# The low part of the weights: ScalarE and an adding GpSimd transfer instead of VectorE's subtraction

## The chip, the cores and the metric

The kernel runs on one core of a Trainium2 chip. The metric is the device time of one execution in microseconds; the median of the two runs of the kernel before is 2105.31 us (2105.11 to 2105.51).

## The reference

One layer on a sequence of 512 tokens with model width 2048, in float32. With DEPTH = 1 only the mixer of kind 0 runs, a gated short convolution, followed by a squared-ReLU MLP:

```
h = rmsnorm(x, mix_norm)
b_gate, c_gate, v = split(h @ conv_w_in, 3)        # 2048 -> 3 * 2048
u = c_gate * v
y = causal depthwise convolution of u, width 3
x = x + (b_gate * y) @ conv_w_out                  # 2048 -> 2048
a = relu(rmsnorm(x, mlp_norm) @ mlp_w1)            # 2048 -> 8192
x = x + (a * a) @ mlp_w2                           # 8192 -> 2048
```

## The kernel before, in words

Activations lie transposed: features on the 128 partitions, the 512 tokens along the free dimension. All weights are one stream of 48 blocks of 2048 x 512 (`NB` = 48): 12 for `conv_w_in` (in the order c, v, b for each quarter), 4 for `conv_w_out`, and 32 for the MLP, where four blocks of `mlp_w1` alternate with four of `mlp_w2`. A block is walked in 16 steps (`KT` = 16) of one 128 x 512 weight tile each, 256 KB in float32, so there are 48 x 16 = 768 steps.

TensorE takes float32r operands. To keep float32 accuracy each weight tile and each activation tile is split into a high part (rounded to float32r) and a low part (what the rounding left out), and a step multiplies low weights by high activations, high by low, and high by high, for each of four column groups of 128: 12 matmuls of 512 columns, in the order given in `tile_products` (L393 to L400). Blocks alternate between the two halves of PSUM's eight banks.

A step's weights go through four hands:

- SyncE loads 1 MB (four tiles, `GRAN` = 4) from HBM into one of two slots of `w_raw` (L137 to L144). It waits until the low parts of the slot's former four tiles are written (`w_lo_ready`, L143).
- ScalarE copies a tile from `w_raw` into `w_hi`, rounding it (`split_hi`, L158 to L167). `w_hi` and `w_lo` are rings of four tiles (`RING` = 4), so step k waits until TensorE has finished step k - 4 (`w_used`, L165).
- VectorE waits for `w_hi_ready` and writes `w_lo` = `w_raw` - `w_hi` (`split_lo`, L224 to L227).
- TensorE waits for `w_lo_ready` (L404) and runs the 12 matmuls; the last of them releases the ring slot through `w_used`.

Between the subtractions VectorE does the other elementwise work: it empties the banks of the block before (`take_c`, `take_v`, `take_b`, `take_up`, `take_resid`), splits the results for the next matrix (`split_z`), writes the low parts of the normed activations (`h_part`), and adds the squares for the norms. `block_step` (L303 to L311) fixes the order by hand: 16 subtractions of the next block, with the four takes behind steps 4, 7, 10 and 13 (`TAKE_AT`).

ScalarE writes the high parts of the activations (`h_part`, L169), squares them (`square_part`, L173), and takes the root of the variance (`root_of`, L182). In block 0 its order for each step is: high part of the activation, high part of the weights, up to two squares; the root stands behind step 13. TensorE sums the squares with a matmul against ones behind step 11 of block 0 and of block 16 (`total`, L418 to L421).

The first four weight tiles come in transfers of 256 KB, interleaved with the first four tiles of x (L130 to L132); the rest of x and the second group of weights are queued behind them. GpSimd does one memset at the start (L154) and nothing else. The queue of each engine is in program order.

Of the kernel before, what the change touches and what calls it, by code (L numbers as in the profile page):

```python
# [25 lines left out]
F32 = mybir.dt.float32  # L26
F32R = mybir.dt.float32r
ALU = mybir.AluOpType
# [16 lines left out]
def conv_mlp_layer(nc, xt, weights, cols_dram, outt, FF):  # L45
# [13 lines left out]
    with ExitStack() as ctx:  # L59
# [3 lines left out]
        def sem(name):  # L63
            return ctx.enter_context(nc.semaphore(name))
# [21 lines left out]
        first_in = [sem(f"first_in{k}") for k in range(GRAN)]  # L86
        raw_in = [sem(f"raw_in{i}") for i in range(NRAW)]
        w_hi_ready = sem("w_hi_ready")
        w_lo_ready = sem("w_lo_ready")
        w_used = sem("w_used")  # L90
        last_tile = sem("last_tile")
        bank_free = sem("bank_free")
# [26 lines left out]
        @block.sync  # L119
        def _(sp):  # L120
            def load_x(k, n):
                s = x_in[X_PARTS.index((k, n))]
                sp.dma_start(resid[:, k:k + n, :], xt_v[:, k:k + n, :]).then_inc(s, 16)

            def load_weights(g, slot):
                sp.dma_start(w_raw[:, slot, :, :],
                             weights[bass.ds(g, 1)].rearrange("a p k n -> p (a k) n")).then_inc(raw_in[slot], 16)


            for k in range(GRAN):  # L130
                load_x(k, 1)
                sp.dma_start(w_raw[:, 0, k, :], weights[0, :, k, :]).then_inc(first_in[k], 16)  # L132
            load_x(*X_PARTS[GRAN])
            load_weights(1, 1)
            for part in X_PARTS[GRAN + 1:]:
                load_x(*part)
            with sp.Fori(1, NG * NB // NRAW) as turn:  # L137
                for slot in range(NRAW):
                    g = NRAW * turn + slot
                    tile = weights[bass.ds(g, 1)].rearrange("a p k n -> p (a k) n")  # L140
                    tile = bass.AP(tile.tensor, sp.snap(tile.offset), tile.ap)

                    sp.wait_ge(w_lo_ready, GRAN * NRAW * turn + GRAN * (slot + 1 - NRAW))  # L143
                    sp.dma_start(w_raw[:, slot, :, :], tile).then_inc(raw_in[slot], 16)  # L144


            for kk in range(DT):
                sp.wait_ge(bank_free, NT * (NB - NQ) + kk + 1)
                sp.dma_start(outt_v[:, kk, :], resid[:, kk, :]).then_inc(stored, 16)
            sp.wait_ge(stored, 16 * DT)  # L150

        @block.gpsimd
        def _(pool):
            nc.gpsimd.memset(ones[:], 1.0).then_inc(ones_ready, 1)  # L154

        @block.scalar
        def _(act):
            def split_hi(b, k, first=False):  # L158
                if first and k < GRAN:
                    act.wait_ge(first_in[k], 16)  # L160
                elif k % GRAN == 0:
                    slot = k // GRAN % NRAW
                    act.wait_ge(raw_in[slot], 16 * (b * (NG // NRAW) + (k // (GRAN * NRAW) + (slot > 0))))
                if not first or k >= RING:
                    act.wait_ge(w_used, KT * b + k + 1 - RING)  # L165
                nc.scalar.activation(w_hi[:, k % RING, :], w_raw[:, k // GRAN % NRAW, k % GRAN, :],  # L166
                                     ACT.Copy).then_inc(w_hi_ready, 1)  # L167

            def h_part(kk, gain):  # L169
                nc.scalar.activation(h_hi[:, kk, :], resid[:, kk, :], ACT.Copy,  # L170
                                     scale=cols[:, gain + kk:gain + kk + 1]).then_inc(h_hi_ready, 1)

            def square_part(kk, norm):  # L173
                if kk == 0:
                    o = square_sum
                else:
                    o = square
                    if kk > 1:
                        act.wait_ge(square_added, (DT - 1) * norm + kk - 1)
                nc.scalar.activation(o, resid[:, kk, :], ACT.Square).then_inc(squared, 1)  # L180

            def root_of(norm):  # L182
                act.wait_ge(var_ready, norm + 1)
                nc.scalar.activation(root, var, ACT.Sqrt).then_inc(root_ready, 1)

            act.dma_start(cols[:], cols_dram).then_inc(cols_in, 16)
            for k in range(KT):
                x_landed(act, k)
                if k == 0:
                    act.wait_ge(cols_in, 16)  # L190
                h_part(k, MIX)
                split_hi(0, k, first=True)
                for kk in SQUARES_AT.get(k, ()):
                    square_part(kk, 0)
                if k == 13:
                    root_of(0)
            with act.Fori(1, OUT0 + 1) as b:
                for k in range(KT):
                    split_hi(b, k)

            for n in range(NQ):
                b = OUT0 + 1 + n
                last = n == NQ - 1
                for k in range(KT):
                    split_hi(b, k)
                    i = k - 6
                    if 0 <= i < NT:
                        act.wait_ge(bank_free, NT * (b - 1) + i + 1)
                        h_part(NT * n + i, MLP)
                        square_part(NT * n + i, 1)  # L210
                    if last and k == 13:
                        root_of(1)
            with act.Fori(MLP0 + 1, NB) as b:
                for k in range(KT):
                    split_hi(b, k)

        @block.vector
        def _(dve):
            def link(ins, on, value):

                ins.then_inc(on, 1)
                dve.wait_ge(on, value)

            def split_lo(b, k):  # L224
                dve.wait_ge(w_hi_ready, KT * b + k + 1)
                nc.vector.tensor_tensor(w_lo[:, k % RING, :], w_raw[:, k // GRAN % NRAW, k % GRAN, :],  # L226
                                        w_hi[:, k % RING, :].bitcast(F32), ALU.subtract).then_inc(w_lo_ready, 1)  # L227

            def h_part(kk, gain):
                dve.wait_ge(h_hi_ready, gain + kk + 1)  # L230
# [71 lines left out]

            def block_step(b, parity, take):  # L303

                for k in range(KT):
                    split_lo(b + 1, k)
                    if k in TAKE_AT:
                        i = TAKE_AT.index(k)
                        if i == 0:
                            dve.wait_ge(w_used, KT * (b + 1))  # L310
                        take(i, ps[NT * parity + i][:])  # L311

            nc.vector.memset(u_pad[:, :, 0:CW - 1], 0.0).then_inc(pad_ready, 1)
            dve.wait_ge(pad_ready, 1)
# [1 line left out]

            for k in range(KT):
                h_part(k, MIX)
                split_lo(0, k)
                for kk in SQUARES_AT.get(k, ()):  # L320
                    if kk > 0:
                        add_square(kk, 0)
                if k == 12:
                    variance(0)
                if k == 14:
                    reciprocal_root(0)
# [11 lines left out]
            for n in range(NQ):  # L338
                b = OUT0 + n
                last = n == NQ - 1  # L340
                for k in range(KT):
                    split_lo(b + 1, k)
                    if k == 4:
                        dve.wait_ge(w_used, KT * (b + 1))
                    if 0 <= k - 4 < NT:
                        take_resid(k - 4, ps[NT * (b % 2) + k - 4][:], n)
                    i = k - 7
                    if 0 <= i < NT:
                        h_part(NT * n + i, MLP)
                        if NT * n + i > 0:  # L350
                            add_square(NT * n + i, 1)
                    if last and k == 12:
                        variance(1)
                    if last and k == 14:
                        reciprocal_root(1)
# [31 lines left out]
        def _(pe):  # L387
# [2 lines left out]

            H, Z = (h_hi, h_lo), (z_hi, z_lo)

            def tile_products(k, i, parity, act):  # L393

                whi, wlo = (w[:, k % RING, P * i:P * (i + 1)] for w in (w_hi, w_lo))
                hi, lo = (a[:, k, :] for a in act)
                for j, (stationary, moving) in enumerate(((wlo, hi), (whi, lo), (whi, hi))):
                    mm = nc.tensor.matmul(ps[NT * parity + i][:], stationary, moving, start=(k == 0 and j == 0),  # L398
                                          stop=(k == KT - 1 and j == 2))
                return mm  # L400

            def products(b, k, parity, act):

                pe.wait_ge(w_lo_ready, KT * b + (k + 1))  # L404
                for i in range(NT):
                    mm = tile_products(k, i, parity, act)
                mm.then_inc(w_used, 1)
# [21 lines left out]
            pe.wait_ge(h_lo_ready, 1)  # L429
            for i in range(NT):  # L430
                nc.tensor.matmul(ps[i][:], w_hi[:, 0, P * i:P * (i + 1)], h_lo[:, 0, :], start=False, stop=False)  # L431
            pe.wait_ge(w_lo_ready, 1)
            for i in range(NT):
                mm = nc.tensor.matmul(ps[i][:], w_lo[:, 0, P * i:P * (i + 1)], h_hi[:, 0, :], start=False, stop=False)  # L434
            mm.then_inc(w_used, 1)
# [55 lines left out]
            banks_free(NB - 1)  # L491
            for k in range(KT - 2):
                products(NB - 1, k, 1, Z)
            pe.wait_ge(w_lo_ready, KT * NB)
            for i in range(NT):
                for k in range(KT - 2, KT):
                    mm = tile_products(k, i, 1, Z)
# [38 lines left out]
```

## Time and profile before

| What | Value |
|---|---|
| Median of two runs | 2105.31 us |
| Span of the profiled execution | 2104.1 us |
| TensorE busy, matmuls | 2094.3 us (100%), 9220 matmuls |
| VectorE busy | 884.3 us (42%) |
| ScalarE busy | 525.0 us (25%) |
| GpSimd busy | 0.4 us |
| Transfers | 205.56 MB read from HBM, 4.19 MB written |
| Granted TensorE clock, whole span | 1.000 |

The page of the profile gives the busy time of each engine, the span in 40 slices, the transfer queues, the chain of work that ended last, and the groups of instructions by source line. Matmuls are pipelined, so a matmul's row is longer than the interval to the next one. Instructions that issue transfers are not counted as busy; a transfer's "landing" is the time from its issue to its completion. The profiled execution's own time is its span of 2104.1 us; the median of the runs stands 1.2 us above it.

### The profile page before, as it was taken

Reading aid. Unit: us, or ns where it says so; the run is one execution under the profiler, and the core shown is the slowest. Engines: PE = TensorE matmul, PEld = TensorE weight load, DVE = VectorE, ACT = ScalarE, POOL = GpSimd, SP = SyncE. Lnnn points to the kernel's source line nnn. Section 1 sums busy time; section 2 is a strip of 40 time slices with the busy share of each in tenths; the row PEclk is TensorE's granted clock in tenths of the full one; section 3 lists DMA queues with packets and bytes.
Section 4 is the critical chain, followed back from the end, with each engine's and each line's share of the span. In section 5 each row is a group of like instructions: output and inputs, shape, how many; then the busy total and the mean of one; then the engine's idle time right before and its main releaser. Section 6 shows DMA issues by size and latency. Waiting matters only on the chain.

```text
span 2104.1 us, 24666 instructions
## 1 busy us (share of the span) xinstructions
PE 2094.3 (100%) x9220; PEld 1732.8 (82%) x9220; DVE 884.3 (42%) x1337; ACT 525.0 (25%) x836; POOL 0.4 (0%) x5
## 2 busy tenths in 40 slices
PE   8999999999999999999999999999999999999999
PEld 7888888888888888888888888888888888888887
DVE  6344353443544454443334443334444333444332
ACT  6222222222233322222222222222222222222221
POOL 0000000000000000000000000000000000000000
PEclk9999999999999999999999999999999999999999
DMA  5322222222222222222222222222222222222223
GB/s 183 118 100 85 95 100 100 100 100 85 95 100 100 101 93 90 98 100 100 100 92 89 99 100 100 100 93 86 100 100 100 100 94 87 99 100 100 100 95 125
DMA packets 32731, 210.35 MB, mean 100 GB/s; under 512 B 3632, under 2 KB 3632, under 8 KB 8240
## 3 DMA queue, kind: packets, MB, share of 16 engines
q1 hardware_dynamic: 32544, 209.73, 27.7%
q8 instruction: 28, 0.46, 0.1%
q14 instruction: 15, 0.12, 0.0%
q10 hardware_dynamic: 144, 0.04, 0.0%
HBM read 205.56 MB, written 4.19 MB: 100 GB/s over the span
## 4 chain that ended last, share of the span: by engine, by line
PE 100%; DMA 0%; ACT 0%; DVE 0%; issue 0%; ACTq 0%
PE ps L398 99%; DMA cols<-in_cols 0%; PE ps L428 0%; PE ps L421 0%; PE ps L431 0%; PE ps L434 0%; ACT L170 0%; ACT h_hi L170 0%; DVE resid L301 0%; ACT w_hi L166 0%; ACTq L190 0%
## 5 line engine op out<-in xcount | busy, mean ns | idle before, releaser
L226 DVE TENSOR_TENSOR w_lo<-w_raw,w_hi 128x512 fp32r<-128x512 f32 x768 | 530.4, 693 | 1155.1 <-ACT w_hi L166 1142.1
L166 ACT ACTIVATE w_hi<-w_raw 128x512 fp32r<-128x512 f32 x768 | 484.9, 632 | 1529.2 <-PE ps L398 1526.1
L398 PE MATMUL ps<-h_hi,w_lo 128*128 128x512 f32 x1788 | 697.5, 390 | 0.1
L398 PE MATMUL ps<-h_lo,w_hi 128*128 128x512 f32 x1788 | 696.3, 389 | 0.0
L398 PE MATMUL ps<-h_hi,w_hi 128*128 128x512 f32 x1788 | 696.2, 389 | 0.0
L398 PE MATMUL ps<-z_lo,w_hi 128*128 128x512 f32 x1280 | 498.4, 389 | 0.0
L398 PE MATMUL ps<-z_hi,w_lo 128*128 128x512 f32 x1280 | 498.4, 389 | 0.0
L398 PE MATMUL ps<-z_hi,w_hi 128*128 128x512 f32 x1280 | 498.3, 389 | 0.0
L398 PEld LDWEIGHTS ps<-h_hi,w_lo 128*128 128x128 f32 x1788 | 335.9, 188 | 71.0 <-issue 1.6
L398 PEld LDWEIGHTS ps<-h_lo,w_hi 128*128 128x128 f32 x1788 | 335.9, 188 | 69.8 <-issue 0.5
L398 PEld LDWEIGHTS ps<-h_hi,w_hi 128*128 128x128 f32 x1788 | 335.7, 188 | 69.9
L398 PEld LDWEIGHTS ps<-z_lo,w_hi 128*128 128x128 f32 x1280 | 240.3, 188 | 50.0
L398 PEld LDWEIGHTS ps<-z_hi,w_lo 128*128 128x128 f32 x1280 | 240.3, 188 | 49.8
L398 PEld LDWEIGHTS ps<-z_hi,w_hi 128*128 128x128 f32 x1280 | 240.3, 188 | 49.7
L272 DVE TENSOR_TENSOR z_lo<-tmp,z_hi 128x512 f32 x80 | 55.4, 693 | 9.8
L301 DVE TENSOR_TENSOR resid<-ps,resid 128x512 f32 (+1 forms) x80 | 54.8, 685 | 7.4 <-PE ps L398 7.4
L295 DVE SCALAR_TENSOR_TENSOR tmp<-tmp 128x512 f32<-128x512 f32 x64 | 44.3, 692 | 2.2
L294 DVE TENSOR_TENSOR tmp<-ps,rstd_b 128x512 f32<-128x512 f32 x64 | 43.8, 684 | 0.0
L271 DVE CAST z_hi<-tmp 128x512 f32 x80 | 34.2, 428 | 12.9 <-DVE tmp L295 10.6
L231 DVE SCALAR_TENSOR_TENSOR h_lo<-resid,cols,h_hi 128x512 fp32r<-128x512 f32 x32 | 23.8, 745 | 6.7 <-ACT h_hi L170 6.5
L286 DVE SCALAR_TENSOR_TENSOR tmp<-u_pad,cols,tmp 128x512 f32<-128x512 f32 x32 | 24.0, 751 | 4.7 <-DVE tmp L286 0.2
L180 ACT ACTIVATE tmp<-resid 128x512 f32<-128x512 f32 x32 | 20.1, 627 | 23.4 <-DVE tmp L241 23.4
(30 smaller groups left out, 135.3 us busy)
## 6 DMA issues: line engine op xcount, KB each, us to landing
w_raw<-in_weights SPq DMA_DIRECT2D x191, 1024.0 KB, 4.8
out<-resid SPq DMA_DIRECT2D x16, 256.0 KB, 5.5
resid<-in_xt SPq DMA_DIRECT2D x3, 1024.0 KB, 12.6
resid<-in_xt SPq DMA_DIRECT2D x4, 256.0 KB, 5.5
w_raw<-in_weights SPq DMA_DIRECT2D x4, 256.0 KB, 6.2
cols<-in_cols ACTq DMA_DIRECT2D x1, 40.0 KB, 3.1
```

The lines of the kernel that those rows point to most:

```text
L166: nc.scalar.activation(w_hi[:, k % RING, :], w_raw[:, k // GRAN % NRAW, k % GRAN, :], ACT.Copy).then_inc(w_hi_ready, 1)
L180: nc.scalar.activation(o, resid[:, kk, :], ACT.Square).then_inc(squared, 1)
L226: nc.vector.tensor_tensor(w_lo[:, k % RING, :], w_raw[:, k // GRAN % NRAW, k % GRAN, :], w_hi[:, k % RING, :].bitcast(F32), ALU.subtract). ...
L231: nc.vector.scalar_tensor_tensor(out=h_lo[:, kk, :], in0=resid[:, kk, :], scalar=cols[:, gain + kk:gain + kk + 1], in1=h_hi[:, kk, :].bitc ...
L271: link(nc.vector.tensor_copy(z_hi[:, bass.ds(idx, 1), :], value), on, count)
L272: link(nc.vector.tensor_tensor(z_lo[:, bass.ds(idx, 1), :], value, z_hi[:, bass.ds(idx, 1), :].bitcast(F32), ALU.subtract), z_ready, ready)
L286: link(nc.vector.scalar_tensor_tensor(out=y, in0=u_pad[:, i, j:j + S], scalar=taps(j), in1=y, op0=ALU.mult, op1=ALU.add), conv_step, done ...
L294: link(nc.vector.tensor_tensor(tmp[:, 0, :], bk, rstd_b[:], ALU.mult), bank_free, NT * b + (i + 1))
L295: link(nc.vector.scalar_tensor_tensor(out=tmp[:, 1, :], in0=tmp[:, 0, :], scalar=0.0, in1=tmp[:, 0, :], op0=ALU.max, op1=ALU.mult), relu_s ...
L301: nc.vector.tensor_tensor(at, bk, at, ALU.add).then_inc(bank_free, 1)
L398: mm = nc.tensor.matmul(ps[NT * parity + i][:], stationary, moving, start=(k == 0 and j == 0), stop=(k == KT - 1 and j == 2))
```

## The change

ScalarE writes a second tile at each step: `w_lo` = -(the weights rounded to float32r), by an activation with scale -1. Then GpSimd issues a transfer of 256 KB from HBM that adds the float32 weights onto `w_lo`, one for each step, 768 in all. TensorE waits for the landing of that transfer, with one semaphore for each of the four ring slots. VectorE's 768 subtractions are gone, and `block_step` does its four takes in a row once the block before is finished. SyncE's load of the next slot waits for ScalarE's negated tile instead of VectorE's result.

```diff
@@ SyncE, load of the weights
-                    sp.wait_ge(w_lo_ready, GRAN * NRAW * turn + GRAN * (slot + 1 - NRAW))
+                    sp.wait_ge(w_neg_ready, GRAN * NRAW * turn + GRAN * (slot + 1 - NRAW))
                     sp.dma_start(w_raw[:, slot, :, :], tile).then_inc(raw_in[slot], 16)
@@ GpSimd
             nc.gpsimd.memset(ones[:], 1.0).then_inc(ones_ready, 1)
+            for b in range(NB):
+                for k in range(KT):
+                    pool.wait_ge(w_neg_ready, KT * b + k + 1)
+                    pool.dma_start(w_lo[:, k % RING, :], weights[NG * b + k // GRAN, :, k % GRAN, :],
+                                   accum_op=ALU.add).then_inc(w_lo_in[k % RING], 16)
@@ ScalarE, split_hi
                 nc.scalar.activation(w_hi[:, k % RING, :], w_raw[:, k // GRAN % NRAW, k % GRAN, :],
                                      ACT.Copy).then_inc(w_hi_ready, 1)
+                nc.scalar.activation(w_lo[:, k % RING, :], w_raw[:, k // GRAN % NRAW, k % GRAN, :],
+                                     ACT.Copy, scale=-1.0).then_inc(w_neg_ready, 1)
@@ VectorE
-            def split_lo(b, k):
-                dve.wait_ge(w_hi_ready, KT * b + k + 1)
-                nc.vector.tensor_tensor(w_lo[:, k % RING, :], w_raw[:, k // GRAN % NRAW, k % GRAN, :],
-                                        w_hi[:, k % RING, :].bitcast(F32), ALU.subtract).then_inc(w_lo_ready, 1)
@@ VectorE, block_step
-                for k in range(KT):
-                    split_lo(b + 1, k)
-                    if k in TAKE_AT:
-                        i = TAKE_AT.index(k)
-                        if i == 0:
-                            dve.wait_ge(w_used, KT * (b + 1))
-                        take(i, ps[NT * parity + i][:])
+                dve.wait_ge(w_used, KT * (b + 1))
+                for i in range(NT):
+                    take(i, ps[NT * parity + i][:])
@@ TensorE
+            def lo_landed(b, k):
+                pe.wait_ge(w_lo_in[k % RING], 16 * (KT // RING) * b + 16 * (k // RING + 1))
...
-                pe.wait_ge(w_lo_ready, KT * b + (k + 1))
+                lo_landed(b, k)
```

The two other calls of `split_lo` (in block 0 and in the blocks of `conv_w_out`) go too, and TensorE's other waits on `w_lo_ready` become `lo_landed`.

## Rows read from the trace of the kernel before

**Rows 1.** The page: busy time of each engine, share of the span, instructions.

```profile
PE 2094.3 (100%) x9220; PEld 1732.8 (82%) x9220; DVE 884.3 (42%) x1337; ACT 525.0 (25%) x836; POOL 0.4 (0%) x5
```

**Rows 2.** The chain that ended last, pieces: start us, us, what.

```profile
12.01 30.16 PE ps L398 x132
42.17 0.86 PE ps L421 x2
43.03 696.68 PE ps L398 x3072
739.72 0.86 PE ps L421 x2
1056.19 1044.78 PE ps L398 x4608
```

**Rows 3.** Groups by line: out<-in, count, busy us, mean ns, idle before.

```profile
L226 DVE TENSOR_TENSOR w_lo<-w_raw,w_hi 128x512 fp32r<-128x512 f32 x768 | 530.4, 693 | 1155.1 <-ACT w_hi L166 1142.1
L166 ACT ACTIVATE w_hi<-w_raw 128x512 fp32r<-128x512 f32 x768 | 484.9, 632 | 1529.2 <-PE ps L398 1526.1
```

**Rows 4.** Timeline at step boundaries: start us, us, engine, line, what, idle before.

```profile
1001.33 0.39 PE L398 MATMUL ps<-z_hi,w_hi 128*128 128x512 f32 x1
1001.33 0.19 PEld L398 LDWEIGHTS ps<-z_hi,w_lo 128*128 128x128 f32 x1
1001.75 0.63 ACT L166 ACTIVATE w_hi<-w_raw 128x512 fp32r<-128x512 f32 x1 [2.09 <-PE ps L398]
1002.42 0.69 DVE L226 TENSOR_TENSOR w_lo<-w_raw,w_hi 128x512 fp32r<-128x512 f32 x1 [2.03 <-ACT w_hi L166]
1003.28 11.22 SPq L144 DMA_DIRECT2D w_raw<-in_weights  x2
1004.48 0.63 ACT L166 ACTIVATE w_hi<-w_raw 128x512 fp32r<-128x512 f32 x1 [2.09 <-PE ps L398]
```

**Rows 5.** Transfers, 1003 to 1010 us: queue, packets, MB, share; then issue to landing.

```profile
q1 hardware_dynamic: 144, 1.05, 44.9%
w_raw<-in_weights SPq DMA_DIRECT2D x1, 1024.0 KB, 4.7
```

**Rows 6.** Transfers, 2085 to 2105 us: queue, packets, MB, share; then issue to landing.

```profile
q1 hardware_dynamic: 720, 1.31, 17.4%
out<-resid SPq DMA_DIRECT2D x5, 256.0 KB, 2.0
```

**Rows 7.** Issuing instructions, by line: duration min/median/max in ns; GpSimd's only own work.

```profile
L144 SPq DMA_DIRECT2D w_raw<-in_weights x190: 332/333/356, 12.9 to 2069.9; - x190
L123 SPq DMA_DIRECT2D resid<-in_xt x7: 396/432/1518, 0.7 to 6.7; - x7
0.74 0.20 POOL L154 MEMSET ones<- 128x128 f32 x1 [0.29 <-POOLq L529]
```

**Rows 8.** ScalarE's timeline in block 0 and at the second norm.

```profile
36.05 0.61 ACT L166 ACTIVATE w_hi<-w_raw 128x512 fp32r<-128x512 f32 x1
44.95 0.62 ACT L166 ACTIVATE w_hi<-w_raw 128x512 fp32r<-128x512 f32 x1
741.88 1.14 ACT L166 ACTIVATE w_hi<-w_raw 128x512 fp32r<-128x512 f32 x2
```

**Rows 9.** Busy time in stretches: PE, PEld, DVE, ACT, POOL, PEclk, DMA share, GB/s.

```profile
10.00:12.00 2.00, 2.00 (x6) 1.52 (x6) 1.64 (x3) 2.00 (x5) 0.00 (x0) 1.00 1.12 425
16.00:18.00 2.00, 2.00 (x11) 1.65 (x10) 1.26 (x3) 1.92 (x4) 0.00 (x0) 1.00 1.06 388
18.00:22.00 4.00, 4.00 (x19) 3.34 (x18) 3.30 (x7) 2.95 (x6) 0.00 (x0) 1.00 1.05 410
```

**Rows 10.** Groups by line: VectorE's operations that are shorter for the same tile.

```profile
L271 DVE CAST z_hi<-tmp 128x512 f32 x80 | 34.2, 428 | 12.9 <-DVE tmp L295 10.6
L284 DVE TENSOR_SCALAR tmp<-u_pad,cols 128x512 f32<-128x512 f32 x16 | 7.8, 487 | 2.4 <-DVE tmp L283 0.2
L272 DVE TENSOR_TENSOR z_lo<-tmp,z_hi 128x512 f32 x80 | 55.4, 693 | 9.8
```

**Rows 11.** The first matmuls by line.

```profile
L428 PE MATMUL ps<-h_hi,w_hi 128*128 128x512 f32 x4 | 2.0, 662 | 6.6 <-ACT w_hi L166 6.6
```

More of the change, by code:

```diff
@@ L88, in conv_mlp_layer @@
         w_hi_ready = sem("w_hi_ready")
-        w_lo_ready = sem("w_lo_ready")
+        w_neg_ready = sem("w_neg_ready")
+        w_lo_in = [sem(f"w_lo_in{i}") for i in range(RING)]
         w_used = sem("w_used")
@@ L318, in _ @@
                 h_part(k, MIX)
-                split_lo(0, k)
                 for kk in SQUARES_AT.get(k, ()):
@@ L341, in _ @@
                 for k in range(KT):
-                    split_lo(b + 1, k)
                     if k == 4:
@@ L431, in _ @@
                 nc.tensor.matmul(ps[i][:], w_hi[:, 0, P * i:P * (i + 1)], h_lo[:, 0, :], start=False, stop=False)
-            pe.wait_ge(w_lo_ready, 1)
+            lo_landed(0, 0)
             for i in range(NT):
@@ L493, in _ @@
                 products(NB - 1, k, 1, Z)
-            pe.wait_ge(w_lo_ready, KT * NB)
+            for k in range(KT - 2, KT):
+                lo_landed(NB - 1, k)
             for i in range(NT):
```

## The prediction

> **What bounds the kernel now.** I read the engines' busy times first: TensorE's matmuls fill 2094.3 of 2104.1 us, VectorE 42%, ScalarE 25%, and GpSimd nothing [rows 1]. The chain that ended last then shows TensorE line 398 without a break from 12.01 us on but for the two sums of squares [rows 2]: 4608 matmuls in 1044.78 us is 0.2267 us each, and twelve make a step of 2.72 us. That is also the distance between two of ScalarE's starts, 1001.75 and 1004.48 [rows 4]. Third, the groups by line: the subtraction that the change removes costs VectorE 530.4 us, and VectorE sat idle 1155.1 us in front of it, while ScalarE sat idle 1529.2 us waiting for TensorE [rows 3]. Both splitters wait for the engine they feed. So VectorE's work is hidden, and taking it away frees nothing on the path: at most the 2104.1 - 2094.3 = 9.8 us outside TensorE's busy time could be won. The question is whether the new way to the low part is still hidden.
>
> **The cover.** In the timeline the last matmul of a step starts at 1001.33; its release lets ScalarE start at 1001.75 on the tile for three steps later, whose first weight load is due at 1001.33 + 3 x 2.72 = 1009.49 [rows 4]. Now `w_lo` is done at 1003.11, 6.4 us early.
>
> **The change, part by part.**
>
> *ScalarE's second tile.* 768 more activations of the shape that takes 632 ns [rows 3]: 485 us, inside the 1529 us of idle time. A step then needs 1.26 of 2.72 us, and the negated tile is ready at 1001.75 + 1.26 = 1003.01. From there to 1009.49 are 6.48 us for the transfer.
>
> *The issue on GpSimd.* No row shows GpSimd issuing anything. Lower end: SyncE's issue, 0.33 us; upper end: the longest issue of the trace, 1.52 us, which stood behind other transfers [rows 7]. I take 1.5, because this transfer has more to describe (a source, a destination to read, one to write). 768 x 1.5 = 1152 us fit into an engine whose only row is 0.20 us [rows 7]. The sequencer's reaction is 1003.28 - (1002.42 + 0.69) = 0.17 us, as SyncE's [rows 4].
>
> *The transfer's engine time.* Five plain stores of 256 KB took 17.4% of 20 us, 0.70 us of all sixteen engines each [rows 6]; a 1 MB load took 44.9% of 7 us, 3.14 us, or 0.79 per tile [rows 5]. An adding transfer isn't there. Bounds: one pass, 0.70; three passes one after the other (read the weights, read `w_lo`, write), 2.09. I take two, 1.39, as a plain store's 0.70 covers its read and its write together, and the second source is one more read.
> The Trainium skill (Collectives: The Full Stack, section "The bandwidth ceiling: the fold count and why AG ≠ RS ≠ AR") says that the engines add without extra cost but must read two sources through one ring, so that the adding step ran at about half the rate of the copying one. By that rule the sum stays as with 1.39; by the one-pass row it would have 0.7 us more to spare; no run here shows it yet.
>
> *Issue to landing.* Overheads are 2.0 - 0.70 = 1.3 us for the store [rows 6] and 4.7 - 3.14 = 1.56 for the load [rows 5]. A transfer alone: 0.17 + 1.5 + 1.56 + 1.39 = 4.6 of the 6.48 us, 1.9 to spare. Every fourth tile meets the 1 MB load, because the same semaphore releases both. If the engines serve both without gaps, the tile lands at the latest at 0.17 + 1.56 + 3.14 + 1.39 = 6.26 us: 0.2 to spare. This is the tightest place. Per group of four steps (10.9 us) the engines need 3.14 + 4 x 1.39 = 8.7 us, 80%.
>
> *SyncE's queue.* Its load now waits for ScalarE's tile, at 1003.01 instead of 1003.11. The slot is wanted about 12 us later (four steps and the ScalarE work), against 4.7 us to land and 8 or so when shared. No cost.
>
> *VectorE's order.* The takes come together at the start of a block. Four of the longest (eight instructions of some 0.7 us) are 22 us of a block's 43.5, and the banks are wanted a block later. No cost; the cover is a whole block.
>
> *The start, not covered.* In block 0 ScalarE's copy of tile 11 starts at 36.05 [rows 8], while TensorE's step 11 starts at 12.01 + 10 x 2.72 = 39.2 [rows 2]. With 1.26 + 4.6 the tile would land at 41.9, 2.7 us late. ScalarE's added 0.63 us in each of eleven steps (up to 7 us), and x and the weights arriving later because the engines are already full from 10 to 22 us [rows 9] (four or five adding transfers at 1.39, about 6 us), push it further. The two overlap, and VectorE's quicker squares give something back: 2.7 + 5, 8 us, ends 2.7 and 16.
>
> *The two norms.* Behind the root, ScalarE's tile 14 starts at 44.95 [rows 8]; landing at 44.95 + 1.26 + 4.6 = 50.8 against step 14 at 43.03 + 2 x 2.72 = 48.5 [rows 2]: 2.3 us. At the second norm 741.88 [rows 8] + 5.86 = 747.7 against 739.72 + 0.86 + 5.44 = 746.0 [rows 2]: 1.7 us.
>
> **Sum:** 2104.1 + 8 + 2.3 + 1.7 = 2116, and with the 1.2 us by which the median of the runs stands above the profiled span, **2117 us**, 0.6% more. Its own range is 2106 to 2147.
>
> **The rivals.**
>
> *A. Hidden, as above:* 2117. For it: the idle times [rows 3] and the spare 1.9 us. Against: the spare 0.2 us at every fourth tile.
>
> *B. Slower: the engines that move the data become the bound.* Place: the sixteen transfer engines. From an engine time a of 1.61 us on, the tile beside the load has used up its cover (6.48 - 0.17 - 1.56 - 3.14); it decides from 1.93 us on, where 3.14 + 4a passes 10.9. With three passes, 0.79 + 2.09 = 2.88 us a step: 2117 + 768 x 0.16 = 2240. *B2*, more than three passes: at four (2.78) 3.57 us a step, 2117 + 768 x 0.85 = 2770. Long gaps might also bring back the pace of the first matmuls, four in 2.0 us busy [rows 11]. Nothing in the profile excludes it: no row has an adding transfer.
>
> *C. GpSimd's issue becomes the bound.* Place: GpSimd's queue, which issues one at a time, each waiting ScalarE's semaphore. It decides at 2.72 us an issue; each 0.1 us beyond costs 77 us. At 3.1 us: 2117 + 290 = 2410. For it: no row prices GpSimd's issue. Against: the issues seen are 0.33 to 1.52 us [rows 7].
>
> *D. VectorE holds GpSimd up.* The 80 casts take 428 ns and the 16 scalings 487, where the same tile takes 693 with two inputs [rows 10], so they run in a faster mode. If the issue stood still meanwhile, 96 x 0.44 = 42 us at most where the cover is used up: 2117 to 2159.
> The Trainium skill (SBUF — State Buffer, section "Who interferes with whom") has such a rule: VectorE's two-port modes lock out GpSimd for the whole instruction, its writing of transfer descriptors included. No run here shows it, for GpSimd issues nothing.
>
> *F. Faster.* At most the 9.8 us; more would need matmuls closer than 0.2267 us, and these touch nothing that changes.
>
> **How the numbers follow.** Chances: A 0.46, B 0.21, B2 0.10, C 0.16, D 0.05, F 0.02. The prediction is A's 2117. A, B, D and half of C make 0.80: from 2104 to 2430. Two per cent (2063 to 2147), about what a measurement of this kernel can tell from no change, holds A and most of D: 0.50; slower 0.48; faster 0.02.
>
> **What would show it.** In the profile after: an issue group on GpSimd's queue, 768 of 256 KB, whose median duration is under 2 us and whose landing is 3 to 5 us (A), or 6 and more (B). Its queue's share of the sixteen engines near 1.39 x 768 / 2104 = 51% (A), 76% (B); a one-pass transfer shows 25%. HBM read near 407 MB. TensorE's idle time before line 398 near 12 us and all of it before 50 us and near 746 us (A), or hundreds of us spread evenly, behind the transfer (B) or with GpSimd's issues end to end (C). VectorE busy 884 - 530 = 354 us, ScalarE 525 + 485 = 1010 us. The prediction falls if the issue passes 2.7 us, the engine time 1.9, or the tile beside the load lands later than 6.5 us.

## The result, and the profile after

The changed kernel takes 2275.7 us (two runs, 2265.8 and 2285.7) against 2105.3 us: a ratio of 1.081, 95% interval 1.073 to 1.089. The forecast was 2117 us, no change; the time lies in the stated range, but in the part that the slower rivals B and C had put there, not at the forecast. The profiled execution, whose span is 2263.9 us, is read here.

The page of the changed kernel answers to [rows 1]: busy time of each engine, then the transfer queues (packets, MB, share of sixteen engines), then the chain that ended last.

```profile
PE 2151.9 (95%) x9220; PEld 1730.7 (76%) x9220; DVE 371.4 (16%) x569; ACT 924.8 (41%) x1604; POOL 667.1 (29%) x773
...
q0 software_dynamic: 110592, 201.38, 53.2%
q1 hardware_dynamic: 32544, 209.73, 28.9%
...
PE 61%; DMA 31%; issue 4%; ACT 3%; SPq 0%; DVE 0%; ACTq 0%; POOL 0%; POOLq 0%
```

The work went where the change sends it: VectorE has 884 - 371 = 513 us less, ScalarE 400 us more, and a new queue, q0, occupies the transfer engines for 53.2%. What is new is in the chain: 31% of the span is followed back to a transfer, where before it was TensorE alone [rows 2]. The groups by line and the transfers by line (KB each, median us from issue to landing) of the same kernel:

```profile
L159 POOL DMA_DIRECT2D w_lo<-in_weights x768 | 666.7, 868 | 1584.1 <-ACT w_lo L174 1526.1
L172 ACT ACTIVATE w_hi<-w_raw 128x512 fp32r<-128x512 f32 x768 | 485.1, 632 | 1304.1 <-PE ps L398 1300.5
L174 ACT ACTIVATE w_lo<-w_raw 128x512 fp32r<-128x512 f32 x768 | 472.3, 615 | 0.0
...
w_lo<-in_weights POOLq DMA_DIRECT2D x768, 256.0 KB, 4.9
w_raw<-in_weights SPq DMA_DIRECT2D x191, 1024.0 KB, 5.4
```

GpSimd sat idle 1584 us and ScalarE 1304 us in front of this work: neither is the bound. A landing of 4.9 us is well inside the cover. So the median over all tiles shows nothing wrong, and the waits have to be read (engine, line, waited for: us in total, times, longest):

```profile
PE ps L398 <- DMA w_lo<-in_weights: 95.1, 87, 3.5
PEld ps L398 <- DMA w_lo<-in_weights: 110.8, 123, 3.2
```

TensorE waits some hundred times, not 768 times, and up to 3.5 us each time. Which steps these are shows when the transfers are asked for one by one. The first fence is the group of four tiles issued from 1010.63 us on, each tile a narrow stretch: the 1 MB load and the fourth tile of the group before, released together, then the first, second and third tile of the next group.

```profile
w_raw<-in_weights SPq DMA_DIRECT2D x1, 1024.0 KB, 5.4
w_lo<-in_weights POOLq DMA_DIRECT2D x1, 256.0 KB, 6.5
...
w_lo<-in_weights POOLq DMA_DIRECT2D x1, 256.0 KB, 5.0
...
w_lo<-in_weights POOLq DMA_DIRECT2D x1, 256.0 KB, 4.0
...
w_lo<-in_weights POOLq DMA_DIRECT2D x1, 256.0 KB, 4.2
```

The second is the group issued from 994.46 us on, in the same order, in front of TensorE's longest wait here.

```profile
w_raw<-in_weights SPq DMA_DIRECT2D x1, 1024.0 KB, 10.0
w_lo<-in_weights POOLq DMA_DIRECT2D x1, 256.0 KB, 10.0
...
w_lo<-in_weights POOLq DMA_DIRECT2D x1, 256.0 KB, 8.4
...
w_lo<-in_weights POOLq DMA_DIRECT2D x1, 256.0 KB, 6.9
...
w_lo<-in_weights POOLq DMA_DIRECT2D x1, 256.0 KB, 5.6
```

The tile beside the load lands last in either group. Over the 188 groups behind block 0 I took each tile's landing from its semaphore, and the time from one matmul's start to the next, less 0.2267 us, from the matmul rows:

```
tile of the group     first   second   third   fourth
median landing, us     5.2     4.2      4.1     6.6
90% of landings, us    6.8     5.5      4.6     8.1
TensorE waits, us      0.9     0.0      3.0   103.7 (in 108 of 188 groups)
```

From issue to the step's first matmul lie 6.5 us, to its weight load 6.3. The fourth tile's median of 6.6 misses that, the others' keep it. Of the 160 us that the profiled execution is longer, 18.5 stand in the start (step 16 begins at 72.5 us, before at 54.0), 104 are waits in front of fourth tiles, and 34 are lost inside the same steps, after the wait. The timeline around 1004.62 us and the stretches behind it (PE, PEld, DVE, ACT, POOL, granted clock, transfer share, GB/s) show what the last ones are:

```profile
1000.75 0.39 PE L398 MATMUL ps<-z_hi,w_hi 128*128 128x512 f32 x1
1004.62 0.77 PE L398 MATMUL ps<-z_hi,w_lo 128*128 128x512 f32 x1 [3.49 <-DMA w_lo<-in_weights]
1005.18 0.63 PE L398 MATMUL ps<-z_lo,w_hi 128*128 128x512 f32 x1
1005.61 0.63 PE L398 MATMUL ps<-z_hi,w_hi 128*128 128x512 f32 x1
...
1005.00:1006.00 1.00, 1.00 (x3) 0.75 (x3) 0.00 (x0) 0.00 (x0) 0.00 (x0) 0.50 1.00 178
1008.00:1009.00 1.00, 1.00 (x6) 0.78 (x6) 0.00 (x0) 0.00 (x0) 0.00 (x0) 1.00 0.00 0
```

After the wait the granted clock is at its lower level of 1.2 GHz (0.50 in the row), the matmuls start 0.43 us apart (1005.18, 1005.61) instead of 0.2267, and from 1008 us on it is back. Ten such spells of 3.4 us stand in this execution, each behind a wait of 2.0 to 3.7 us. Nine of them lie behind block 0, where at half pace they cost some 15 of the 34 us; of the rest, 14 us stand between the first and the second matmul behind a wait.

### The profile page after: what moved, and what is told of

It reads as the page before. It is cut to its first block, busy times and chain, and to the rows that moved or that the text cites. A ratio compares the mean times of both kernels' runs of the same rounds, so it can differ in the third digit from the quotient of the medians.

```text
span 2263.9 us, 24463 instructions
## 1 busy us (share of the span) xinstructions
PE 2151.9 (95%) x9220; PEld 1730.7 (76%) x9220; DVE 371.4 (16%) x569; ACT 924.8 (41%) x1604; POOL 667.1 (29%) x773
## 3 DMA queue, kind: packets, MB, share of 16 engines
q0 software_dynamic: 110592, 201.38, 53.2%
q1 hardware_dynamic: 32544, 209.73, 28.9%
## 4 chain that ended last, share of the span: by engine, by line
PE 61%; DMA 31%; issue 4%; ACT 3%; SPq 0%; DVE 0%; ACTq 0%; POOL 0%; POOLq 0%
PE ps L398 61%; DMA w_lo<-in_weights 31%; ACT w_lo L174 3%; DMA w_raw<-in_weights 1%; ACT w_hi L172 1%; ACT tmp L188 0%; ACT h_hi L178 0%; SPq L124 0%; ACTq L171 0%; DVE tmp L244 0%; SPq L133 0%; PE ps L421 0%; POOL w_lo L159 0%; DVE tmp L248 0%; ACTq L221 0%
## 5 line engine op out<-in xcount | busy, mean ns | idle before, releaser
L159 POOL DMA_DIRECT2D w_lo<-in_weights x768 | 666.7, 868 | 1584.1 <-ACT w_lo L174 1526.1
L398 PE MATMUL ps<-h_hi,w_lo 128*128 128x512 f32 x1788 | 712.6, 399 | 61.7 <-DMA w_lo<-in_weights 61.1
L398 PE MATMUL ps<-z_hi,w_lo 128*128 128x512 f32 x1280 | 506.4, 396 | 34.7 <-DMA w_lo<-in_weights 34.0
L174 ACT ACTIVATE w_lo<-w_raw 128x512 fp32r<-128x512 f32 x768 | 472.3, 615 | 0.0
L304 DVE TENSOR_TENSOR resid<-ps,resid 128x512 f32 (+1 forms) x80 | 49.9, 683 | 766.8 <-PE ps L398 766.8
L297 DVE TENSOR_TENSOR tmp<-ps,rstd_b 128x512 f32<-128x512 f32 x64 | 44.2, 691 | 562.1 <-PE ps L398 560.5
L269 DVE TENSOR_TENSOR tmp<-ps,rstd_b 128x512 f32<-128x512 f32 x16 | 11.1, 691 | 177.9 <-PE ps L398 177.5
L274 DVE CAST z_hi<-tmp 128x512 f32 x80 | 36.8, 460 | 12.3 <-DVE tmp L298 10.1
L286 DVE TENSOR_TENSOR tmp<-ps,rstd_b 128x512 f32<-128x512 f32 x16 | 11.1, 691 | 163.7 <-PE ps L398 163.3
```

The source lines that it names most:

```text
L159: pool.dma_start(w_lo[:, k % RING, :], weights[NG * b + k // GRAN, :, k % GRAN, :], accum_op=ALU.add).then_inc(w_lo_in[k % RING], 16)
L174: nc.scalar.activation(w_lo[:, k % RING, :], w_raw[:, k // GRAN % NRAW, k % GRAN, :], ACT.Copy, scale=-1.0).then_inc(w_neg_ready, 1)
L269: link(nc.vector.tensor_tensor(tmp[:, 0, :], bk, rstd_b[:], ALU.mult), bank_free, NT * b + (i + 1))
L274: link(nc.vector.tensor_copy(z_hi[:, bass.ds(idx, 1), :], value), on, count)
L286: link(nc.vector.tensor_tensor(t, bk, rstd_b[:], ALU.mult), bank_free, NT * b + (i + 1))
L297: link(nc.vector.tensor_tensor(tmp[:, 0, :], bk, rstd_b[:], ALU.mult), bank_free, NT * b + (i + 1))
```

## The experiments

**The load in four parts.** Theory 1 says that the fourth tile is late because its transfer stands behind the 1 MB load.

```diff
-  sp.wait_ge(w_neg_ready, GRAN * NRAW * turn + GRAN * (slot + 1 - NRAW))
-  sp.dma_start(w_raw[:, slot, :, :], tile).then_inc(raw_in[slot], 16)
+  for k in range(GRAN):
+      tile = ...                                   # tile k of the group
+      sp.wait_ge(w_neg_ready, GRAN * NRAW * turn + (GRAN * (slot - NRAW) + k + 1))
+      sp.dma_start(w_raw[:, slot, k, :], tile).then_inc(raw_in[GRAN * slot + k], 16)
```

> Edit: the 1 MB load of four tiles becomes four loads of 256 KB, each released by the negated tile that frees its place; nothing else changes and the bytes are the same. Theory 1 (the fourth tile of each group is late because its adding transfer stands behind 3 us of the 1 MB load): each tile now meets 0.8 us of load, all land about 5 us after the issue, within the 6.3 us of cover, the waits behind the fourth tiles go from 104 us to under 15, and the time is 2120 to 2140 us (the start's 19 us stay). Rival 1 (the sixteen engines are too busy in sum, 82%): the bytes are unchanged, so 2250 to 2290 us. Rival 2 (the cover is too short for any tile): waits spread over all four places, over 2200 us.

2139.6 us, 1.017 (1.015 to 1.018). Its queues, its transfers and its waits:

```profile
q0 software_dynamic: 110592, 201.38, 54.5%
q1 hardware_dynamic: 115056, 209.77, 39.1%
...
w_raw<-in_weights SPq DMA_DIRECT2D x768, 256.0 KB, 5.4
w_lo<-in_weights POOLq DMA_DIRECT2D x768, 256.0 KB, 5.5
...
PE ps L397 <- DMA w_lo<-in_weights: 13.7, 15, 3.8
```

All four places land at a median of 5.5 us, and the 95 us of waits are 14. Theory 1 holds, at the upper edge of its range. Rival 1 falls: the bytes are the same, and the engines are even busier by the profile (54.5% and 39.1% of the span in the two queues against 53.2% and 28.9%). Not how much they have to do stops TensorE, but the 1 MB load that comes at once beside one tile.

The edit changes more than the size of the load: it spreads the releases over four steps, and the load's packets shrink from 8 KB to 2 KB (32544 packets in q1 before, 115056 now). No run separates these. What the traces show is that the delay goes with the bytes beside the tile. Taking the start of a transfer's first 2 KB packet as its first row, the median from issue to first row is 1.6 us for the third tile of the changed kernel, 4.2 us for the fourth, beside 1 MB, and 2.2 us for every tile here, beside 256 KB: 0.65 us more instead of 2.7, a quarter.

**The load one step later.**

```diff
-  sp.wait_ge(w_neg_ready, GRAN * NRAW * turn + GRAN * (slot + 1 - NRAW))
+  sp.wait_ge(w_neg_ready, GRAN * NRAW * turn + (GRAN * (slot + 1 - NRAW) + 1))
```

> Edit: the 1 MB load is released one step later, by the first negated tile of the next group. Theory 1: the late tile is whichever is issued together with the load, so the waits move from the steps with k mod 4 = 3 to those with k mod 4 = 0, of the same size; landing beside the load about 6.6 us median, the fourth tile's falls to about 4.2; time 2240 to 2300 us. Rival 3 (something of the fourth tile itself, its place in HBM or in the ring): the waits stay at k mod 4 = 3.

2296.0 us in a single run. The waits by place are 138.6, 0.8, 2.3 and 2.5 us: they moved to the first tile, whose landing is now 6.7 us at the median, while the fourth tile's is 4.2. Theory 1 holds and rival 3 falls: nothing of the fourth tile itself matters, only its company.

**Copying instead of adding.**

```diff
-  pool.dma_start(w_lo[...], weights[...], accum_op=ALU.add).then_inc(...)
+  pool.dma_start(w_lo[...], weights[...]).then_inc(...)
```

> Edit: GpSimd's transfer no longer adds, it only copies the weights over the negated tile, so the low part is wrong by the high part; the number and size of transfers and all waits stay. It prices the addition by itself. If the addition doubles the engine time (as one more source to read would), a tile takes 0.7 to 0.8 us of the sixteen engines instead of 1.57, and the fourth tile lands about 0.8 us earlier, 5.8 us, inside the cover: theory 1 then expects 2120 to 2150 us. If the long engine time is that of any transfer issued by GpSimd, 1.57 stays and the time stays near 2275. A rival by which waits come from GpSimd's issue (0.86 us) also expects no change.

2131.4 us, 1.012 (1.010 to 1.014). GpSimd's issue and its queue's share in this kernel:

```profile
L159 POOL DMA_DIRECT2D w_lo<-in_weights x768 | 409.6, 533 | 1707.4 <-ACT w_lo L173 1707.4
...
q0 software_dynamic: 110592, 201.38, 33.2%
```

The addition costs GpSimd 868 - 533 = 335 ns an issue and the engines 1.57 - 0.92 = 0.65 us a tile (53.2% of 2263.9 us and 33.2% of 2130.0 us, over 768). The tile beside the load lands at 5.3 us instead of 6.6, inside the cover: 0.3 us of that stand before its first row, as much as the issue is shorter, and 1.0 us behind it. Most of what is left of the loss is the start's (step 16 begins at 68.4 us instead of 54.0), and fourth tiles are waited for 7.7 us in all. So the addition is what pushes the collision over the edge; behind block 0 the plain transfer is all but hidden.

**ScalarE's second tile alone.** The kernel before, with the negated tile written as well and overwritten by the subtraction.

```diff
+  nc.scalar.activation(w_lo[...], w_raw[...], ACT.Copy, scale=-1.0).then_inc(w_neg_ready, 1)
...
-  dve.wait_ge(w_hi_ready, KT * b + k + 1)
+  dve.wait_ge(w_neg_ready, KT * b + k + 1)
```

> Edit to the kernel before: ScalarE also writes the negated tile into the low part's place, and VectorE's subtraction, which stays, waits for that and overwrites it; GpSimd issues nothing. It prices ScalarE's second activation alone. Theory 1 (the 768 activations lie in ScalarE's idle time): within 5 us of before, 2105 to 2110 us. Rival 4 (ScalarE's longer turn, 1.2 us, takes part in the loss): 2130 us or more.

2109.4 us, 1.0017 (1.0007 to 1.0027). TensorE's waits for the low part:

```profile
PE ps L401 <- DVE w_lo L229: 3.3, 4, 1.3
```

All four lie in the first 55 us, three of 0.64 to 0.68 us and one of 1.27; behind block 0 TensorE hardly waits at all. ScalarE's longer turn costs 4 us, all but a fraction in the start; rival 4 falls.

**Waiting later in the step.** If lateness is all, a longer cover should heal it too.

```diff
-  lo_landed(b, k)
-  for i in range(NT):
-      mm = tile_products(k, i, parity, act)         # low x high, high x low, high x high
+  pe.wait_ge(w_hi_ready, KT * b + (k + 1))
+  ...                                               # eight products of w_hi
+  lo_landed(b, k)
+  ...                                               # four products of w_lo
```

> Edit: within a step TensorE runs its eight products of the high weights first and waits for the landing only before the four products of the low weights; the 1 MB load and GpSimd's adding transfer stay as in the changed kernel. The tile may land 8 x 0.227 = 1.8 us later, so the cover grows from 6.3 to 8.1 us after the issue. Theory 1: of the fourth tiles' landings (median 6.6, 90% under 8.1, longest 10.0 us) only the last tenth still stops TensorE, waits behind fourth tiles fall from 104 to under 20 us, and the time is 2115 to 2145 us. Rival 1 (the engines are too busy in sum): 2250 us or more, the waits only move. Rival 5 (long landings follow from TensorE's stops, or grow with the cover): over 2170 us.

2186.6 us, 1.038 (1.036 to 1.040): theory 1's range is missed, and rival 5's forecast came true. Half of the loss is gone, but the landings grew with the cover. Two groups of this kernel, the load and the tile beside it, issued at 994.4 and at 1005.3 us, and the medians over all:

```profile
w_raw<-in_weights SPq DMA_DIRECT2D x1, 1024.0 KB, 5.2
w_lo<-in_weights POOLq DMA_DIRECT2D x1, 256.0 KB, 6.4
...
w_raw<-in_weights SPq DMA_DIRECT2D x1, 1024.0 KB, 7.1
w_lo<-in_weights POOLq DMA_DIRECT2D x1, 256.0 KB, 8.3
...
w_lo<-in_weights POOLq DMA_DIRECT2D x768, 256.0 KB, 5.9
w_raw<-in_weights SPq DMA_DIRECT2D x191, 1024.0 KB, 6.8
```

The median landings by place are 6.5, 5.1, 4.5 and 7.9 us, all of them longer than in the changed kernel. Sorted by what was still in flight of the third tile's transfer when the fourth was issued, the fourth lands at 6.4 us (under 1.2 us left, 58 groups), 8.0 (1.2 to 1.6, 75) and 9.1 (1.6 to 2.2, 47); in the changed kernel the same sorting gives 6.5, 7.7 and 8.9, in 131, 46 and 9 groups. So the refined theory, which this sorting suggests and does not prove: a group leaves work over to the next, the load and the tile beside it come later for it, and lateness grows from group to group until TensorE stops, which delays the next issue and lets the engines clear. With the longer cover TensorE stops later, and so the backlog stands higher.

**Copying one tile in four,** on top of the late wait: the third of each group, or, as a control, the first.

```diff
+  add = {} if k % GRAN == 2 else dict(accum_op=ALU.add)      # control: k % GRAN == 0
-  pool.dma_start(w_lo[...], weights[...], accum_op=ALU.add)
+  pool.dma_start(w_lo[...], weights[...], **add)
```

> Edit on top of the late wait (2186.6 us): for the third tile of each group of four, the one in flight when the 1 MB load is released, GpSimd only copies instead of adding, so those tiles' low part is wrong by the high part; 0.6 us less engine time there, the adding transfer beside the load stays. Theory 1, refined (the load and then the fourth tile land late where the third tile's transfer still occupies the engines, so lateness builds up once TensorE no longer stops): the fourth tile's landing falls from 7.9 us median to about 6.5, the waits from 62 to under 20 us, 2120 to 2145 us. Rival 7 (long landings come from the fourth tile's own transfer, or from HBM): they stay near 7.9 us, 2170 us or more.

> Control to the run before: the same edit for the first tile of each group instead of the third, the same engine time saved at another place, so the first tiles' low part is wrong by the high part. Refined theory 1: the first tile comes behind the late fourth one, two tiles before the load; what it saves helps the third tile's transfer to end in time only in part; fourth tiles land at 7 to 8 us median, 2150 to 2186 us, more than the run before. Rival 1 (only the engines' sum counts): the same time as with the third tile copied, within 10 us.

2128.6 us (2122.5 to 2132.5) with the third copied and 2136.9 us (2129.2 to 2150.3) with the first; 1.010 (1.008 to 1.012) and 1.017 (1.013 to 1.021). The fourth tile lands at 6.6 and at 6.8 us instead of 7.9, and TensorE's waits (here with the third, then with the first tile copied) are

```profile
PE ps L414 <- DMA w_lo<-in_weights: 7.6, 7, 2.7
...
PE ps L414 <- DMA w_lo<-in_weights: 10.8, 16, 1.9
```

Rival 7 falls: saving 0.65 us at another tile cures the fourth. But the control was to stay above 2150 us and did not: it matters little which tile is relieved, the 8 us between the two are about their scatter. For this pair it was rival 1's forecast, the same time within 10 us, that came true. "Only the third tile's remains" was too narrow; "only the sum of the engines' work" is no better, because the split load has the full sum and no backlog. One reading is that lateness is handed from each tile to the next all around the group, so that a saving anywhere breaks the chain. What fits all runs, argued and not tested by itself, is a queue that is served in bursts with little slack: about 9.5 us of engine time (3.2 for the load, 4 x 1.57) in a group of 10.9.

**The start by VectorE,** on top of the split load: block 0 as before the change, so ScalarE writes no negated tile there either.

```diff
-  for b in range(NB):                               # GpSimd
+  for b in range(1, NB):
...
+  dve.wait_ge(w_hi_ready, k + 1)                    # VectorE, block 0
+  nc.vector.tensor_tensor(w_lo[...], w_raw[...], w_hi[...].bitcast(F32), ALU.subtract).then_inc(w_lo0_ready, 1)
```

> Edit on top of the split load: in block 0 VectorE subtracts the low part as in the kernel before, and GpSimd's adding transfers begin with block 1. Theory 1: the start's loss (step 16 begins at 72.5 us in the changed kernel, 19 us later than before) is that of sixteen adding transfers through full engines and of ScalarE's longer turn, and disappears: 2139.6 - 17 gives 2118 to 2126 us. Rival 6 (the start is late because of the order on VectorE or the way the first loads are cut): under 5 us are won, 2135 us or more.

2122.7 us, 1.008 (1.007 to 1.010): 17 us less than the split load alone, and step 16 begins at 53.7 us. In the split load alone it began at 66.0, so 12 of the 17 us are the start's; between the profiled executions lie 14 us, and the rest is within the runs' scatter. The start's loss is the transfers' and ScalarE's together; of ScalarE's part the run with its second tile alone shows some 3 us (step 16 at 57.3 us instead of 54.0).

**All three together:** split load, start by VectorE, late wait.

> Edit: split load, block 0 by VectorE, and the late wait of TensorE together. Theory 1: nothing of the transfer is left on the path but stray late tiles; 2104 to 2112 us, and no less than 2100 us, because TensorE's 9216 products of 0.227 us are the floor in either kernel. A rival that sees a gain from freeing VectorE: under 2100 us. A rival that sees engine traffic slowing TensorE itself: 2115 us or more with matmuls more than 0.227 us apart.

2109.0 us, 1.0023 (1.0012 to 1.0034). Its busy times and TensorE's remaining waits:

```profile
PE 2094.4 (99%) x9220; PEld 1731.8 (82%) x9220; DVE 380.2 (18%) x585; ACT 916.9 (44%) x1588; POOL 655.1 (31%) x757
...
PE ps L410 <- DMA w_lo<-in_weights: 1.3, 1, 1.3
PE ps L425 <- DMA w_lo<-in_weights: 0.9, 1, 0.9
```

All but 3.5 us of what the change cost is found, and nothing is won: TensorE's 2094.4 us are those of [rows 1], with VectorE at 18%. No version tried beats the kernel before, and by the first paragraph of the prediction none of this kind can by more than 9.8 us.

## Where the prediction held and where it failed

- **What bounds the kernel, and that freeing VectorE wins nothing:** right; shown by all three edits together.
- **ScalarE's second tile at no cost:** right but for the start, 4 us.
- **The issue on GpSimd,** 1.5 us taken: 0.87 measured. What rival C needed, 2.72 us, did not come. The reaction was 0.29 us (end of the negated tile to the issue), not 0.17.
- **The engine time of the adding transfer,** 1.39 taken between 0.70 and 2.09: 1.57 measured, and 0.92 for the same transfer without the addition. The runs show a factor of 1.7 against the plain transfer from the same engine, and 2.0 to 2.2 against the plain transfers of [rows 5, 6]. By the Trainium skill (Collectives: The Full Stack, section "The bandwidth ceiling: the fold count and why AG ≠ RS ≠ AR") a step that reads two sources runs at about half the rate of a copy. Trace and sentence agree in kind; for the same issuing engine the measured 1.7 decides.
- **Issue to landing: this step failed.** For the tile beside the load I summed 6.26 us, "at the latest", against 6.48. Measured from the end of the negated tile it is 0.29 + 6.6 = 6.9 us at the median, 8.4 for every tenth. 0.12 us of that are the reaction and 0.18 the engine time. The rest is the overlap. For a transfer alone the sum had counted the issue, 1.5 us; beside the load it left that out, on the condition "If the engines serve both without gaps". They did not: the load's stretch came on top of the issue. The third tile moves its first row 1.6 us after its issue and lands at 4.1, the fourth moves it at 4.2 (4.15 to 4.31 in eight of ten groups) and lands at 6.6. This alone misses the cover, for in the 131 of 188 groups with under 1.2 us left of the third tile's transfer the fourth still lands at 6.5. What is left of the third tile's transfer goes with the late landings, 7.7 us and 8.9 in the other groups, and the load itself took 5.4 us instead of 4.7, up to 10.0. A sum with 0.2 us to spare and no term for what is left over was not a bound, and the likeliest case should not have rested on it.
- **The start:** 8 us between 2.7 and 16, and 2.3 for the norm. Measured together 18.5. The two terms were too small by nearly half; only with the upper end of 16 do they come near it. What I missed is the very first tile: TensorE's first low products waited 5.7 us at 16.18 us, for a transfer that landed 8.7 us after its issue among the loads of x. Behind this wait the matmuls start 0.43 us apart, the pace of the lower clock level, until 21.4 us; before the change that pace ended at 12.3 us. The wait for tile 14 behind the norm was 2.8 us (2.3 forecast), at the second norm 2.5 (1.7 forecast).
- **SyncE's queue and VectorE's order at no cost:** the load is never late enough to stop ScalarE for more than 3.5 us in all, and VectorE waits for TensorE, not the other way round.
- **Rivals.** What happened stands at B's first threshold, "From an engine time a of 1.61 us on, the tile beside the load has used up its cover", reached at 1.57 already; but B priced the sum of the engines' work, three passes, which the split load refutes. The 2240 us that it gave are near the result for another reason, and that the range holds the result is luck: it reaches so far for B and C. D shows in the same trace: GpSimd's issue takes 862 ns at the median and 1163 at most, 4.7 us over all 768, and a cast of VectorE up to 569 ns instead of 428. Of the 35 issues that take over 30 ns longer than the median 34 overlap a cast, and all 32 casts of over 440 ns overlap an issue, so the two do hold each other up, but for 4.7 us of issue time in all. The Trainium skill (SBUF — State Buffer, section "Who interferes with whom") says that a cast of VectorE in a two-port mode and GpSimd's writing of transfer descriptors block each other, and the trace agrees.
- **What would show it.** The signs that I had named for A (issue under 2 us, landing of 3 to 5 us, share near 51%) came true in a kernel that is 8% slower, because they are medians and sums over all tiles. The sign that told A apart was TensorE's idle time, near 12 us and all of it before 50 us and near 746 us: it came to 95 us in front of line 398, over the whole span. Of those by which A falls one came true: "the tile beside the load lands later than 6.5 us".

## What to carry to other kernels

Price a transfer by the worst place in its pattern, not by its median: ask which other transfer the same semaphore releases, add that transfer's time to the landing alone instead of letting it cover a part of it, and add what is still in flight from the tile before. Where one large load and many small ones share the engines and the small ones have a deadline, cut the large one to the same grain; here that alone gave back 136 of 170 us without moving a byte less. And before moving work off an engine, look at what that engine waits for: VectorE waited for the engine it fed, so there was nothing to win.

## What the runs showed of the hardware

- The adding transfer of 256 KB, 128 rows of 2 KB, costs GpSimd 862 ns to issue, the plain one 530 ns; the sixteen engines 1.57 and 0.92 us; issue to landing, for the third tile of a group, 4.1 and 3.4 us.
- A 256 KB transfer issued 0.1 us behind a 1 MB load from another queue moves its first row 4.2 us after its issue, where the third tile's does after 1.6 us and one issued behind a 256 KB load after 2.2. How far the load is by then does not change this: 126 of its 128 rows had started in the group issued from 1010.63 us on, and 73 in the group from 994.46 us. An estimate from the rows' durations comes near both delays: one sixteenth of a load's 128 rows is eight, and eight of the 1 MB load's rows take 8 x 0.31 = 2.5 us, eight of the 256 KB load's 8 x 0.084 = 0.67, against 2.7 and 0.65 us measured. Whether an engine finishes its share of the load first is not shown.
- A longer cover made the transfers slower (7.9 us instead of 6.6 beside the load), and the stops that it took away may have been clearing the queue: when the fourth tile was issued, 1.3 us of the third tile's transfer were left at the median instead of 1.0. Why some of the sixteen engines are then up to 2 us later than the first (the fourth tile's first engine ends at 6.1 us, its last at 7.9) is open; it wasn't tried.
- In the changed kernel ten waits of 2.0 to 3.7 us were followed by 3.4 us at the lower clock level, and ten others of 2.0 to 2.9 us were not. What tells them apart is open.
